# Front of a two-layer diffusion trunk: side modulation on TensorE in half steps, selection in quarters, value tiles between attention steps

### Which function is being tuned?

```python
def reference(...):                      # DEPTH = 2: layer 0 attention + gating, layer 1 convolution
    for l in range(DEPTH):
        sh1, sc1, g1, sh2, sc2, g2 = split(silu(c) @ ada_w[l] + ada_b[l], 6)   # 6 x 1024 per layer
        csh1, csc1 = the same of c_ctx, layer 0 only
        h = rms_norm(x) * (1 + sc1) + sh1                    # x: 512 tokens, ctx: 256 tokens
        if l == 0:
            q, k, v, u, vg = split(h @ w_in)                 # k, v also of the context
            a = differential attention of 4 heads over 768 keys, blocks of 128 queries
            g = u * (sgu_w @ layer_norm(vg))                 # spatial gating, chunks of 128
            y = concat(a, g) @ w_out
        else:
            y = conformer_conv(h)                            # pointwise, 31 taps, pointwise
        x = x + g1 * y
        x = x + g2 * peer_ffn(rms_norm(x) * (1 + sc2) + sh2)

def peer_ffn(h):                                             # per block of 128 tokens
    q = (h @ wq).reshape(n, 8, 2, 128)                       # 8 heads, two sides
    s = einsum('nhpd,hpkd->nhpk', q, keys)                   # 16 lists of 128 scores
    v1, i1 = top_k(s[:, :, 0], 16);  v2, i2 = top_k(s[:, :, 1], 16)
    top_s, pos = top_k(v1[..., :, None] + v2[..., None, :], 16)   # 16 of 256 pairs
    idx = (i1 * 128 + i2) at pos;  g = softmax(top_s)        # 128 experts per token
    act = gelu(w_down[idx] . h)
    return sum(g * act * w_up[idx])
```

### Which lines change?

The side modulation (20 units) is computed by TensorE alone, and a unit is two phases of one half each, where it was one phase; its result follows two units later. The selection works on quarters (four lists of scores, two heads, 32 slots), where it worked on halves, its scratch tiles lie elsewhere in the arena, and the gathers wait for a quarter. The norm tiles of the front are turned one at a time between key tiles, except the first three. The list of the front is written anew: value phases stand between the first steps of the attention, and eight phases of the selection stand ahead of the gathers, the rest beside them.

```diff
...
+QUARTERS = 4
...
-    def ada(self, kind, units):
-        return Stage(kind, parts=units, cost=(2,) * (len(units) + 3))
+    def ada(self, kind, units, lag):
...
-        s = Stage("front_norms", cost=(2, 4, 4, 4, 4))
+        s = Stage("front_norms", cost=(2,) * 7)
         s.std = self.take("std_ready")
         s.h = self.take("h_ready", NT)
         s.tile = [self.tile() for _ in range(NT)]
-        for i in range(NT // 2):
-            s.claim(1 + i, *s.tile[2 * i:2 * i + 2])
+        s.claim(1, *s.tile[:3])
+        for t in range(3, NT):
+            s.claim(t, s.tile[t])
...
-        s = Stage("select", layer=layer, b=b, cost=(4.2,) * 4 + (3,) + SELECT_COST * 2)
+        s = Stage("select", layer=layer, b=b, cost=(4.2, 4.2, 2) + (3,) * (5 * QUARTERS))
         s.ht = self.so_far("ht_ready")
-        s.chunks, s.keys, s.q, s.s = [], [], [], []
+        s.chunks = [self.chunk(WQ_CH[layer] + q) for q in range(QUARTERS)]
+        s.keys = [self.chunk(KEY_CH, (layer * 2048 + half * 1024, layer * 2048 + (half + 1) * 1024)) for half in range(2)]
+        s.q, s.s = [self.tile() for _ in range(QUARTERS)], [self.tile() for _ in range(QUARTERS)]
+        for q in range(QUARTERS):
+            s.claim(3 * q, s.q[q])
+            s.claim(3 * q + 2, s.s[q])
+            s.read(s.chunks[q], 3 * q, 3 * q + 1, s.q[q], 0)
         for half in range(2):
-            wq = [self.chunk(WQ_CH[layer] + 2 * half + j) for j in range(2)]
-            s.chunks += wq
-            s.keys.append(self.chunk(KEY_CH, (layer * 2048 + half * 1024, layer * 2048 + (half + 1) * 1024)))
-            s.q.append(self.tile(2))
-            s.s.append(self.tile(2))
-            s.claim(5 * half, s.q[half])
-            s.claim(5 * half + 4, s.s[half])
-            for j in range(2):
-                s.read(wq[j], 5 * half + 2 * j, 5 * half + 2 * j + 1, s.q[half], j)
-            s.read(s.keys[half], 5 * half + 4, 5 * half + 4, s.s[half], 1)
-        s.qt = self.take("pq_ready", 2)
-        s.sc = self.take("scores_ready", 2)
-        s.top = self.take("cand_ready", 2)
-        s.exp = self.take("gate_exp", 2)
-        s.done = self.take("topk_ready", 2)
+            s.read(s.keys[half], 6 * half + 2, 6 * half + 5, s.s[2 * half + 1], 0)
...
 AHEAD = (12, 8)
-SELECT_COST = (5, 5, 5, 4, 4, 4, 3)
...
 FRONT = """
-k0 k1 f3 l0 u0 k2 f4 k3 u1 k4 k5 u2 k6 k7 u3 k8 k9 u4 k10 k11 u5
-q0 q1 k12 u6 v0 v1 q2 u7 v2 v3 u8 v4 v5 u9 v6 v7 u10 v8 v9 u11 v10 v11 u12
-a0 g0 g1 a1 a2 u13 a3 g2 g3 a4 a5 a6 a7 a8 u14 g4 a9 a10 p0 a11 u15 a12 p1 p2 u16 p3 p4 p5
-n0 u17 n1 u18 n2 u19 s0 s1 u20 s2 s3 u21 s4 s5 s6 u22 s7 s8 s9 s10 s11
+f2 k0 f3 k1 u0 f4 k2 f5 u1 k3 f6 u2 l0 k4 u3 k5 u4 k6 u5 k7 u6 k8 u7 k9 u8 k10 u9 k11 u10
+q0 u11 q1 u12 k12 v0 u13 v1 u14 q2 a0 u15 v2 u16 v3 a1 u17 v4 u18 v5 u19 a2 v6 u20 v7 u21 v8 u22 v9 u23 v10 u24 v11 u25
+a3 a4 u26 a5 g0 u27 a6 g1 u28 u29 a7 g2 u30 g3 u31 a8 a9 g4 u32 a10 p0 a11 u33 a12 p1 u34 p2 u35 p3 p4 p5
+n0 u36 u37 n1 u38 u39 n2 s0 u40 s1 u41 s2 u42 s3 u43 s4 s5 s6 s7
 """
+SIDE_BY = ["pe"] * 20
...
-    first = p.ada("ada", [p.unit(0, sec, j, "pe", True) for sec in (SH1, SC1) for j in range(2)])
+    first = p.ada("ada", [p.unit(0, sec, j, "pe", True) for sec in (SH1, SC1) for j in range(2)], 1)
     norms = p.front_norms()
-    p.order += [(first, 0), (first, 1), (norms, 0), (first, 2), (first, 3), (first, 4), (norms, 1), (first, 5), (first, 6),
-                (norms, 2)]
+    p.order += [(first, 0), (first, 1), (norms, 0), (first, 2), (first, 3), (norms, 1)] + [(first, n) for n in range(4, 10)]
     k = p.heads("k", list(range(NT)), K_CH)
     sections = [(0, G1), (0, SH2), (0, SC2), (0, G2), (1, SH1), (1, SC1), (1, G1), (1, SH2), (1, SC2), (1, G2)]
-    side = p.ada("side_ada", [p.unit(layer, sec, j, "dve" if j else "pe") for layer, sec in sections for j in range(2)])
+    side = p.ada("side_ada", [p.unit(layer, sec, j, SIDE_BY[2 * n + j]) for n, (layer, sec) in enumerate(sections) for j in range(2)], 2)
     q = p.heads("q", [CTX // P], Q_CH, first=True)
...
-    begun = [(select, n) for n in range(12, len(select.cost))]
+    begun = [(select, n) for n in range(8, len(select.cost))]
...
-        onehot = at(2048, 1024).rearrange("p (s n) -> p s n", n=TOPK)
-        top_f = at(4096, 256).rearrange("p (g n) -> p g n", n=TOPK)
-        part_u = at(4352, 256).bitcast(U32).rearrange("p (a n) -> p a n", a=2)
-        part_f = at(4608, 256).rearrange("p (a n) -> p a n", a=2)
+        onehot = at(2048, 512).rearrange("p (s n) -> p s n", n=TOPK)
+        part_u = at(0, 256).bitcast(U32).rearrange("p (a n) -> p a n", a=2)
+        part_f = at(256, 256).rearrange("p (a n) -> p a n", a=2)
+        top_f = at(512, 256).rearrange("p (g n) -> p g n", n=TOPK)
...
                 for n in range(SLOTS_PER_BLOCK):
-                    if n % (SLOTS_PER_BLOCK // 2) == 0:
-                        pool.wait_ge(S["topk_ready"], 2 * s.index + 2 * n // SLOTS_PER_BLOCK + 1)
+                    if n % (SLOTS_PER_BLOCK // QUARTERS) == 0:
+                        pool.wait_ge(S["topk_ready"], QUARTERS * s.index + QUARTERS * n // SLOTS_PER_BLOCK + 1)
                     k = n % RING
...
-                for i in range(n + 3):
-                    if i >= 3 and s.parts[i - 3].row:
-                        u = s.parts[i - 3]
+                for i in range(n + s.lag):
+                    yield
+                    if i >= s.lag and s.parts[i - s.lag].row:
+                        u = s.parts[i - s.lag]
...
-                    yield
+                    for _ in range(1 if t == 0 else 2):
+                        yield
...
+                for n in range(3 + 5 * QUARTERS):
+                    q = n // 3
+                    if q < QUARTERS and n % 3 == 1:
+                        evacuate(pq_t[:, 4 * q:4 * q + 4, :].rearrange("p g n -> p (g n)"), s.q[q], tile_ap(s.q[q], 512), "pq_ready")
+                    if q < QUARTERS and n % 3 == 2:
+                        evacuate(scores[:, 4 * q:4 * q + 4, :].rearrange("p g n -> p (g n)"), s.s[q], tile_ap(s.s[q], 512),
+                                 "scores_ready")
+                    if n >= 3 and (n - 3) % 5 == 3:
+                        exponent((n - 3) // 5)
+                    yield
...
-                for i in range(n + 3):
-                    if i >= 3 and not s.parts[i - 3].row:
-                        u = s.parts[i - 3]
-                        dve.wait_ge(side_out, u.n + 1)
-                        sums = side_b[:, 0:8].rearrange("p (k c) -> p c k", c=2)
-                        cols = slice(u.j * 4, u.j * 4 + 4)
...
-                    if i < n and s.parts[i].by == "dve":
-                        u = s.parts[i]
-                        line = line_of(u)
-                        if u.n >= len(lines):
-                            dve.wait_ge(side_out, u.n - len(lines) + 1)
-                        for h, (buf, there, before) in enumerate(u.halves):
+                for i in range(n + s.lag):
...
+                        if h and i >= s.lag and not s.parts[i - s.lag].row:
+                            u = s.parts[i - s.lag]
...
+                        if i < n and s.parts[i].by == "dve":
+                            u = s.parts[i]
+                            line, (buf, there, before) = line_of(u), u.halves[h]
...
-                        dve.sem_inc(side_line["dve"], 1)
-                    yield
+                            if h:
+                                dve.sem_inc(side_line["dve"], 1)
+                        yield
...
-                for _ in range(5):
-                    yield
-                for half in range(2):
-                    if half:
-                        yield
-                    dve.wait_ge(S["scores_ready"], s.sc + half + 1)
-                    lists, heads = range(8 * half, 8 * half + 8), range(4 * half, 4 * half + 4)
+                for _ in range(3):
+                    yield
+                for q in range(QUARTERS):
+                    dve.wait_ge(S["scores_ready"], s.sc + q + 1)
+                    lists, heads = range(4 * q, 4 * q + 4), range(2 * q, 2 * q + 2)
                     best8(top_v, top_i, lambda g: scores[:, g, :], lists)
                     yield
                     next8(top_v, top_i, lambda g: scores[:, g, :], lists)
-                    pairs(half)
+                    pairs(q)
                     yield
                     best8(best_v, best_p, lambda h: cand[:, h, :], heads)
                     yield
                     next8(best_v, best_p, lambda h: cand[:, h, :], heads)
-                    shares(half)
-                    for side in range(2):
-                        yield
-                        numbers(half, side)
-                    yield
-                    combine(half)
+                    shares(q)
+                    numbers(q, 0)
+                    yield
+                    numbers(q, 1)
+                    combine(q)
                     dve.sem_inc(S["topk_ready"], 1)
-                yield
```

(150 more changed lines are left out.)

15 lines of the change are left out of this document (1 added, 14 removed).

### What does the profiler show before the change?

One profiled execution on the slowest core, in us unless ns is written; L12 is line 12 of the kernel. 1 busy time (PEld: TensorE's weight loads), 2 busy tenths in 40 slices (PEclk: granted clock), 3 DMA queues, 4 the chain that ended last, 5 costly groups with the idle time before them and its releaser, 6 DMA issues.

```text
span 3373.0 us, 38103 instructions
## 1 busy us (share of the span) xinstructions
PE 2381.1 (71%) x13016; PEld 991.0 (29%) x13016; DVE 2222.7 (66%) x5436; ACT 1243.3 (37%) x3641; POOL 1149.7 (34%) x1076
## 2 busy tenths in 40 slices
PE   5797577767776778597676696685577567766666
PEld 2344423422332134252134152251124112421111
DVE  1434666595648755946956848679966897595444
ACT  2111146334633454343343342343343334343333
POOL 0000134343433333333433433333433433244332
PEclk9797778778887789797788698786788678876676
DMA  7465799999999999999999999899999999999998
GB/s 281 176 235 193 274 382 396 422 413 408 421 423 418 411 354 418 403 364 403 421 384 422 418 387 404 318 422 391 421 391 422 418 420 388 422 419 419 421 421 357
DMA packets 170483, 1288.64 MB, mean 382 GB/s; under 512 B 19632, under 2 KB 20528, under 8 KB 24112
## 3 DMA queue, kind: packets, MB, share of 16 engines
q0 software_dynamic: 154368, 1124.14, 82.0%
q1 hardware_dynamic: 15920, 162.07, 11.7%
HBM read 1284.04 MB, written 2.10 MB: 381 GB/s over the span
## 4 chain that ended last, share of the span: by engine, by line
PE 31%; DMA 28%; DVE 28%; issue 7%; ACT 5%; POOL 1%; DVEq 0%; SPq 0%; ACTq 0%; POOLq 0%
DMA ring<-in_experts,expert 27%; PE psum L1702 11%; DVE ring L1403 10%; DVE arena L1289 6%; PE psum L1467 6%; PE psum L1481 4%; PE psum L1648 3%; PE psum L1439 2%; PE psum L1453 1%; DVE arena L1315 1%; POOL ring L755 1%; ACT diag L1020 1%; DVE arena L1356 1%; PE psum L1611 1%; ACT shares_of L1019 1%
## 5 line engine op out<-in xcount | busy, mean ns | idle before, releaser
L1702 PE MATMUL psum<-ring,diag 64*64 64x512 f32 x8192 | 1407.3, 803 | 758.8 <-ACT diag L1020 747.4
L755 POOL DMA_INDIRECT ring<-in_experts,expert x1024 | 1124.0, 1098 | 1894.1 <-PE psum L1702 1727.1
L1403 DVE CUSTOM_DVE_ANT_0 ring<-ring,h 128x1024 f32<-128x1024 f32 x1024 | 1222.8, 1222 | 641.3 <-DMA ring<-in_experts,expert 619.7
L1702 PEld LDWEIGHTS psum<-ring,diag 64*64 64x64 f32 x8192 | 304.0, 165 | 1706.4 <-ACT diag L1020 1454.3
L1018 ACT ACTIVATE acts<-dots 128x1 f32<-128x1 f32 x1024 | 206.5, 202 | 1581.8 <-DVE dots L1403 1522.7
L1020 ACT ACTIVATE diag<-ident_half,shares_of 128x64 f32<-128x64 f32 x1024 | 356.0, 348 | 33.4
L1019 ACT ACTIVATE shares_of<-acts,gate 128x1 f32<-128x1 f32 x1024 | 301.7, 295 | 33.3
L1481 PE MATMUL psum<-arena,weights 128*128 128x128 f32 x1920 | 251.0, 294 | 25.8 <-DMA weights<-in_chunks 25.8
L1289 DVE SCALAR_TENSOR_TENSOR arena<-kept,taps,arena 128x128 f32<-128x128 f32 x960 | 263.2, 343 | 2.3
L1481 PEld LDWEIGHTS psum<-arena,weights 128*128 128x128 f32 x1920 | 240.1, 207 | 78.2 <-issue 47.9
L1439 PE MATMUL psum<-ident,arena 128*128 128x128 f32 x464 | 94.5, 365 | 91.0 <-DVE arena L1225 51.0
(11 more groups left out here) (194 smaller groups left out, 1618.6 us busy)
## 6 DMA issues: line engine op xcount, KB each, us to landing
weights<-in_chunks SPq DMA_DIRECT2D x66, 2048.0 KB
ring<-in_chunks POOLq DMA_DIRECT2D x46, 1024.0 KB, 5.4
ring<-in_experts,expert POOLq DMA_INDIRECT x1024
ring<-in_chunks SPq DMA_DIRECT2D x4, 2048.0 KB, 9.0
weights<-in_chunks SPq DMA_DIRECT2D x16, 512.0 KB
x<-in_x SPq DMA_DIRECT2D x1, 2048.0 KB, 14.3
kept<-in_chunks POOLq DMA_DIRECT2D x2, 1024.0 KB, 18.5
out_x<-x SPq DMA_DIRECT2D x4, 512.0 KB
```

What stands on the lines that cost most here:

```text
L755: pool.indirect_dma_start(out=ring[:, k, :], out_offset=None, in_=table, in_offset=bass.IndirectOffsetOnAxis(ap=expert[:, s.b % 2, n:n + 1 ...
L1403: dve.tensor_tensor_reduce(out=ring[:, k, 0:D], in0=ring[:, k, 0:D], in1=h2[:, s.b % 2, :], scale=1.0, scalar=0.0, op0=ALU.mult, op1=ALU.a ...
L1702: pe.matmul(ffn_out[rows_out, r * COLS:(r + 1) * COLS], diag[rows_in, k, :], ring[rows_in, k, D + n * COLS:D + (n + 1) * COLS], start=Fals ...
```

### How fast was the old version?

| what | value |
|---|---|
| time, median of 3 | 3370.09 us (3364.9 to 3372.78) |
| profiled execution, its own time | 3374.83 us |
| its span | 3373.0 us |
| TensorE matmul busy | 2381.1 us (71%) |
| VectorE busy | 2222.7 us (66%) |
| ScalarE busy | 1243.3 us (37%) |
| indirect gathers | 1024, 1124.14 MB, 82.0% of the 16 DMA engines' span |
| chain that ended last | PE 31%, DMA 28%, DVE 28%, issue 7%, ACT 5% |
| mean granted TensorE clock | 0.791 |

### What was predicted before the run?

The prediction took the 1024 gathers, with DMA engines 98% busy, to bound the kernel; an earlier first gather would carry through: 3370 - 24 (selection) - 24 (front: side modulation and order) = 3322 us, range 3292 to 3350.

### What happened to the run time?

The kernel needs nearly the same time, 0.19% less.

| kernel | median us | runs | ratio to before |
|---|---|---|---|
| before | 3370.22 (3362.44 to 3377.56) | 20 | |
| changed | 3364.07 (3355.02 to 3371.08) | 20 | 0.9981 [0.9973, 0.9988] |

The change makes the kernel 6 us faster, 0.2%. The profiled execution spans 3359.8 us, where the one before has 3373.0. The first gather is issued 71.6 us earlier, at 313.5 us instead of 385.1, and nearly all of that is gone at the end.

What follows compares the result with a forecast made beforehand.

Steps and rivals of the forecast that it cites:

- That the gather stage keeps its length: After the first gather: DMA engines busy 98% from 1300 us, so nearly all of an earlier first gather reaches the end.
- The selection, 24 us: Ahead of the first gather: quarters put 28 us of selection work there instead of 52, a gain of 24 us.
- The side modulation, 4 us net: In the front: all units on TensorE remove 30 to 35 us of waits but add about 29 us of work.
- The order of the front, 20 us: In the front: value tiles and half steps between attention steps, norm tiles one at a time, cover waits worth 20 us.
- The way to the other side: Seven later blocks: finer selection steps delay ring slots by 2% of 2988 us, 60 us, giving about 3382; slower 0.04.

### Why was the prediction wrong?

The forecast was 3322 us (3292 to 3350); the kernel takes 3364.07 us, where it took 3370.22. The direction was right; the step that failed is the first. The main cause is a weight buffer: the selection in quarters keeps a key chunk in one of the two large buffers, so TensorE waits 140.4 us for projection weights instead of 25.8, and with the keys in a buffer of their own the kernel took 3331.89 us.

**That the gather stage keeps its length, so that an earlier first gather is an earlier end: wrong, and this decided the outcome.** The prediction took a DMA share of 98% for a fixed length. The changed kernel starts its gathers 71.6 us earlier and then needs 58.4 us more for them (3046.3 us instead of 2987.9). In the blocks after the first, 39.8 us are lost (2585.9 to 2625.7). Most of this is the lifetime of one weight chunk. The selection by quarters keeps the key chunk in one of two buffers over two quarters, so three of four projection chunks per block are loaded only after the projection before them, while TensorE, in order, waits. With the keys in a small buffer of their own, and nothing else changed in the order of any engine, the wait fell to 4.4 us and the kernel took 3331.89 us. With the kernel before the change and only that chunk held longer, the wait rose to 175.7 us and the kernel took 3434.59 us, 64 us more. With the later selections put back to halves it took 3319.75 us.

The step is not wrong everywhere. The kernel before, with only its modulation moved to TensorE, starts gathering 17.3 us earlier and its gather stage stays as long (block 0 395.5 us, the rest 2586.9). And the mean of 98% hid two blocks: in the kernel before, the third and the fifth had a DMA share of 0.96 (391 and 383 GB/s), and there some 20 us of waiting per block went with 11.3 and 17.3 us of length. In the sixth, at 1.00 and 414 GB/s, they went with 1.3.

**What the first block took back was not foreseen.** Block 0 takes 416.4 us instead of 397.8. The weight waits are not the reason, though three of them lie in it: with the keys in their own buffer it takes 416.6, and with all later selections in halves 414.7. Eight phases of its selection stand ahead of the first gather, where it was twelve, so the last quarter's projection, scores and loads now share the gather stage. Up to the first gather the changed kernel moved 247 GB/s x 313.5 us = 77.4 MB and the one before 217 x 385.1 = 83.6 MB; the 6.1 MB between them, at 403 GB/s, are an estimated 15 us. The runs fit this: the front that was shortened but still moved 83.5 MB cost the stage nothing, and the four kernels that moved some 77.4 MB all have a block 0 of 414.7 us or more. No run isolates the term.

**The selection, 24 us: right.** From its first projection to the first gather it is 28.3 us instead of 51.9, a gain of 23.6.

**The side modulation, 4 us net: mis-sized, by both of its terms.** It was put at 33 us of waits removed, out of the 36.9 us that TensorE waits for modulation weights, against 29 us of added work. Of the 36.9 us, 23 lie in the first 34 us of the execution, ahead of every side unit, and the changed kernel has nearly the same; from 50 us to the selection the wait was only 13.8 us and is 7.3 now. Yet the move brings 17 us: the first gather is 17.3 us earlier when it alone is made in the kernel before, and 17.6 later when every second unit goes back to VectorE in the changed one (3389.65 us). In the old order TensorE's idle time from 50 us to the selection falls by 18 us (61.2 to 43.0) and its busy time grows by 3 (222.0 to 225.1); in the new order, from every second unit on VectorE to none, idle falls by 29 (47.3 to 18.2) and busy grows by 14 (203.4 to 217.0). So the idle time had other reasons than late loads, and the added work cost far less than 29 us. That goes with the clock: TensorE was granted 0.95 of full speed in this stretch, where it had 0.83, and a half of a unit takes about 1.0 us in the changed kernel, not 1.94.

**The order of the front, 20 us: mis-sized.** With every second unit on VectorE, the new front alone starts the first projection at 300.7 us instead of 333.2: 32.5 us. Altogether the front gave 71.6 us where 48 were predicted, and the stage behind took 58.4 us of it. That the kernel came out faster at all is luck: with the 48 us of the forecast and the stage as it turned out, it would have been some 10 us slower than before (an estimate, 58.4 - 48).

**The way to the other side** was that finer selection steps in the later blocks delay the ring by 60 us. It had the size and the place right, but not the mechanism, and a low chance. The finer steps themselves cost far less: with keys of their own the later blocks take 2599.5 us in quarters and 2589.0 us in halves, 10.5 us more, each from one profiled execution. ScalarE then loads function tables 166 times instead of 138, at 1283 ns, and VectorE's one-hot operations take 692 ns for 512 elements, where 1024 took 1225. Which of the two makes the 10.5 us is open. VectorE's wait for the quarters' exponentials, 34.6 us in the changed kernel, is gone in the one with keys of their own.

The Trainium skill, in "Trainium Kernel Development and Optimization", section "Best Practices", advises to double-buffer so that transfers and compute overlap. The traces agree: two buffers in turn left 25.8 us of waiting, the same two with one of them held left 140.4.

### What carries over to other kernels?

When an operation is cut finer, read the lifetime of every shared input again: an operand that is used in one piece before and in two after holds its buffer across them, and a double buffer silently becomes a single one. A DMA share of 98% over a stage is a mean and no proof that the stage's length is fixed: read it block by block. Here the waits cost most in the two blocks where the share was lowest. In an engine that works in order, one late operand stops the work that frees the ring. Count also what a cut moves from the front into the full stage, since there it costs its bytes. And before a wait is taken as a gain, see when it happens: most of the one counted here lay ahead of the work that was changed.

### What did the runs show of the hardware that was not expected?

- Where TensorE was busier, its granted clock was higher. From 50 us to the selection it was busy 78% of the stretch (222.04 of 283.2 us) at a granted clock of 0.83 before, and 92% (217.00 of 235.2 us) at 0.95 after. With every second unit on VectorE it was busy 81% at 0.88, with all units on TensorE in the old order 84% at 0.90. These are means over stretches in which the clock goes between 1.2 and 2.4 GHz.
- The share of busy DMA engines hardly shows a wait of this kind. During one selection, from 921 to 1005 us, it is 1.01 in the changed kernel and 1.01 in the one with keys of their own, at 415 and 422 GB/s, while 24 gathers were issued in the first and 27 in the second. The count of gathers and GpSimd's 11.02 us of waiting show it.
- Waiting is not lost one for one: 115 us more of TensorE waiting for weights go with 39.8 us in the later blocks, and 150 us with 64 us in the kernel before with the chunk held. It was lost above all where the DMA engines had gaps before (share 0.96): with the chunk held, the third and the fifth block grew by 18.5 and 20.9 us, and the last three by 2.5 us together.
- A switch of ScalarE's function shows in every kernel as a load of 1283 ns (166 of them, 213 us, in the changed one). The Trainium skill, "ScalarE: Activation LUTs", section "What ACT_TABLE_LOAD costs", states the same 1283 ns for the load, so the trace agrees.
- The same front was not equally fast in all executions: the changed kernel and the two with the same front issued their first gathers at 313.5, 312.2 and 309.6 us, and the kernel before and the one with the chunk held at 385.1 and 379.4. Differences of some 5 us in one profiled execution are therefore not read here.
